# A hybrid decoder layer on eight cores: tenth ring slot, memory attention by pairs, output projection in halves

**Profiler page.** The page is one execution under the profiler, slowest core; times in us unless marked ns, Lnnn a source line. Parts: engine busy times, 40 slices in busy tenths (PEclk is TensorE's granted clock), DMA queues, the critical chain, the costliest instruction groups (busy, mean ns, idle before and its releaser), DMA issues.

```text
span 599.2 us, 7559 instructions; the slowest of 8 cores (594.2 to 599.2 us)
## 1 busy us (share of the span) xinstructions
PE 579.4 (97%) x3250; PEld 426.0 (71%) x3250; DVE 270.1 (45%) x346; ACT 171.8 (29%) x232; POOL 116.2 (19%) x72
## 2 busy tenths in 40 slices
PE   5899999999999999999999999999999999999995
PEld 5578888888888888888888887647867357544442
DVE  2837544445354354354353433892942442132213
ACT  4724322123122222232222311662025332122111
POOL 2689996000000000000000000526810000000000
PEclk7889999999999999999999999999999999999998
DMA  7996223123232232231212322496459999999990
GB/s 198 329 321 215 94 72 140 72 85 126 70 125 86 71 140 71 86 125 70 72 70 71 140 71 91 185 290 212 169 184 341 313 337 342 339 345 322 331 341 21
DMA packets 18164, 106.14 MB, mean 177 GB/s; under 512 B 2769, under 2 KB 3921, under 8 KB 6098
## 3 DMA queue, kind: packets, MB, share of 16 engines
q1 hardware_dynamic: 18128, 105.65, 52.2%
q10 hardware_dynamic: 2, 0.00, 0.0%
HBM read 105.38 MB, written 0.26 MB: 176 GB/s over the span
## 4 chain that ended last, share of the span: by engine, by line
PE 93%; DVE 3%; DMA 2%; ACT 1%; issue 1%; SPq 0%; ACTq 0%
PE bank L1201 22%; PE bank L1202 22%; PE bank L1203 22%; PE bank L1208 15%; PE bank L1219 6%; PE bank L1243 2%; DMA hT<-in_xT 2%; PE bank L1220 1%; DVE n_lo L830 1%; PE bank L1266 1%; PE bank L1267 1%; DVE w_lo L1173 1%; ACT n_hi L466 0%; DVE o_r L826 0%; PE bank L1256 0%
## 5 line engine op out<-in xcount | busy, mean ns | idle before, releaser
L1201 PE MATMUL bank<-n_hi,w_hi 128*128 128x512 f32 x384 | 153.0, 398 | 8.2 <-DVE w_lo L1173 8.2
L1202 PE MATMUL bank<-n_lo,w_hi 128*128 128x512 f32 x384 | 151.6, 395 | 0.0
L1203 PE MATMUL bank<-n_hi,w_lo 128*128 128x512 f32 x384 | 151.3, 394 | 0.0
L814 DVE TENSOR_TENSOR w_lo<-w_raw,w_hi 128x2048 fp32r<-128x2048 f32 (+1 forms) x37 | 83.3, 2255 | 34.2 <-ACT w_hi L456 34.2
L1201 PEld LDWEIGHTS bank<-n_hi,w_hi 128*128 128x128 f32 x384 | 73.2, 191 | 25.7 <-issue 10.2
L456 ACT ACTIVATE w_hi<-w_raw 128x2048 fp32r<-128x2048 f32 (+1 forms) x37 | 68.6, 1860 | 71.2 <-PE bank L1203 68.1
L1203 PEld LDWEIGHTS bank<-n_hi,w_lo 128*128 128x128 f32 x384 | 73.4, 191 | 15.5
L1202 PEld LDWEIGHTS bank<-n_lo,w_hi 128*128 128x128 f32 x384 | 73.4, 191 | 15.3 <-issue 0.2
L1201 PE MATMUL bank<-h_hi,w_hi 128*128 128x512 f32 x176 | 68.7, 390 | 1.7 <-issue 1.7
L1203 PE MATMUL bank<-h_hi,w_lo 128*128 128x512 f32 x176 | 68.5, 389 | 0.0
L1202 PE MATMUL bank<-h_lo,w_hi 128*128 128x512 f32 x176 | 68.5, 389 | 0.0
(11 more groups left out here) (214 smaller groups left out, 662.9 us busy)
## 6 DMA issues: line engine op xcount, KB each, us to landing
w_raw<-in_weights SPq DMA_DIRECT2D x94, 1024.0 KB, 13.7
hT<-in_xT SPq DMA_DIRECT2D x4, 512.0 KB, 9.6
w_raw<-in_weights SPq DMA_DIRECT2D x4, 256.0 KB, 9.0
memT_raw<-in_memT SPq DMA_DIRECT2D x1, 1024.0 KB, 23.4
w_raw<-in_weights SPq DMA_DIRECT2D x2, 512.0 KB, 3.6
mem_raw<-in_mem SPq DMA_DIRECT2D x1, 1024.0 KB, 10.6
const<-in_constants SPq DMA_DIRECT2D x1, 416.5 KB, 12.4
out_yT<-y SPq DMA_DIRECT2D x1, 256.0 KB, 2.6
```

Of the source, the lines that this page charges most:

```text
L814: dve.tensor_tensor(w_lo[s][:, 0:w], w_raw[s][:, 0:w], w_hi[HI_SLOT[n]][:, 0:w].bitcast(F32), ALU.subtract).then_inc(w_lo_dve, 1)
L1201: pe.matmul(dst, w[0], x[0], start=first, stop=False)
L1202: pe.matmul(dst, w[0], x[1], start=False, stop=False)
L1203: return pe.matmul(dst, w[1], x[0], start=False, stop=last)
```

**Starting point.**

| | us |
|---|---|
| median of 3 runs | 599.86 (599.39 to 613.11) |
| the profiled execution | 600.94 |
| its span on the slowest core (core 1) | 599.2 |
| spans of the eight cores | 594.2 to 599.2 |

**Computes.**

```python
def reference(...):
    h = h + 0.5 * swiglu_ffn(rms_norm(h, ffn1_norm), ffn1_w_gu, ffn1_w_down)       # width 2816
    h = h + hybrid_mixer(rms_norm(h, mix_norm), ...)     # convolution and differential attention
    h = h + memory_cross_attention(rms_norm(h, xattn_norm), rms_norm(mem, mem_norm), w_xq, w_xkv, w_xo)
    h = h + 0.5 * swiglu_ffn(rms_norm(h, ffn2_norm), ffn2_w_gu, ffn2_w_down)
    return rms_norm(h, final_norm)

def memory_cross_attention(h, mem_n, w_xq, w_xkv, w_xo):     # 4 heads of 256, 256 memory tokens
    q = (h @ w_xq).reshape(bsz, seq, X_HEADS, X_HEAD_DIM)
    k, v = jnp.split(mem_n @ w_xkv, 2, axis=-1)
    s = jnp.einsum("bshd,bmhd->bhsm", q, k) * (X_HEAD_DIM ** -0.5)
    p = jax.nn.softmax(s, axis=-1)
    o = jnp.einsum("bhsm,bmhd->bshd", p, v)
    return o @ w_xo
```

**Modification.** The ring has ten slots for nine. `v`, `xk` and `mem_sqs` move from the residual's place (`TR`, 56 to 72 KB) to `H + 16 KB`, so both 8 KB halves of `TR` take weight tiles once `own_copied` and `xg_lo_done` are counted; `o_r`, `conv_y`, `ln_r`, `op_b`, `u_win`, `pos_i` move onto places that are dead. `down1` waits for each bank by itself. The memory attention is done pair by pair, the fillers are gone, the banks of `xv`, the turned weights and the mix change with it. `down2` tiles are cut so that all chunks of output half 0 come first; half 0's copy, fold, addition, squares and reduction go into the stream, and the squares of half 1 are summed by TensorE without VectorE's reduction.

```diff
@@ banks @@
-    return {"q": 0, "out": 2, "xq": 4, "xv": 6, "xo": 2, "down2": 2}[kind] + b
+    return {"q": 0, "out": 2, "xq": 4, "xv": 4, "xo": 2, "down2": 2}[kind] + b
-MIXED_BANK = (6, 7, 2, 3, 4, 5, 0, 1)
+MIXED_BANK = (4, 5, 6, 7, 0, 1, 2, 3)
-SLOTS = 9
+SLOTS = 10
-RAW_BUFFERS += [(AT["q", 1] + 0.5, N_TILES)]
-
-RAW_BUFFERS += [(AT["xk", 3] + 0.5, N_TILES)] * 2 + [(AT["xk", 3] + 0.7, N_TILES)]
+RAW_BUFFERS += [(AT["conv_a", 0] + 0.5, N_TILES)] * 2
+
+RAW_BUFFERS += [(AT["xk", 3] + 0.5, N_TILES), (AT["xk", 3] + 0.7, N_TILES)]
@@ load @@
-                elif s == SLOTS + 9:
+                elif s in (SLOTS + 9, SLOTS + 10):
                     sp.wait_ge(own_copied, 1)
                     sp.wait_ge(xg_lo_done, 2 * DC)
-                elif s in (SLOTS + 10, SLOTS + 11):
+                elif s == SLOTS + 11:
                     sp.wait_ge(xs_done, 2)
@@ scalar, xk and down2 @@
-                    if i:
+                    if i in (1, 2):
                         xk_copy(i - 1)
                     if i == 3:
-                        xk_copy(3)
                         load_table(ACT.Exp)
                         x_exps(0)
+                        xk_copy(2)
+                        xk_copy(3)
                         pT_copy(0)
-                    if i == FC // 2 - 1:
+                    if i == 7:
+                        own_square(2, 0)
+                    elif i == FC // 2 - 1:
                         copy_rows("down2", 1, n)
-                        own_square(2, 0)
                         own_square(2, 1)
                         own_root(2)
@@ vector, k 0, xk and down2 @@
                     turn_query()
+                    dve.wait_ge(q_done, 4)
                     sum_taps(0)
                     if i == 3:
+                        x_maximum(0)
+                        xk_copy(2)
+                        x_fold(0)
                         xk_copy(3)
-                        x_maximum(0)
-                        x_fold(0)
+                        pT_copy(0)
                         x_maximum(1)
-                        pT_copy(0)
                         x_fold(1)
-                    if i == FC // 2 - 1:
+                    if i == 5:
                         copy_rows("down2", 0, n)
+                    elif i == 7:
                         add_own(2, 0, 0.5)
+                        own_reduce(2, 0)
+                        own_gain(2, 0)
+                    elif i == FC // 2 - 1:
                         add_own(2, 1, 0.5)
-                        own_reduce(2, 0)
-                        own_reduce(2, 1)
-                        own_gain(2, 0)
                         own_gain(2, 1)
@@ tensor, mix @@
+            def mix(p, chunks):
+                heads = slice(p * P, (p + 1) * P)
+                for j in chunks:
                     for t in range(MT):
-                        last = halved(bank[:, MIXED_BANK[j], 0:M], mem_raw[:, t, j * P:(j + 1) * P],
-                                      pT[:, t, :], t == 0, t == MT - 1)
-                    last.then_inc(mm_done, 1)
+                        last = halved(bank[:, MIXED_BANK[j], heads], mem_raw[:, t, j * P:(j + 1) * P],
+                                      pT[:, t, heads], t == 0, t == MT - 1)
+                    if p:
+                        last.then_inc(mm_done, 1)
@@ tensor, down1 @@
-                    else:
-                        pe.wait_ge(hT_ready, DC * g + HALF * half)
                     pe.wait_ge(h_lo_done, c1)
                     for j in range(HALF):
+                        if (g, half) != (0, 0):
+                            pe.wait_ge(hT_ready, DC * g + HALF * (half - 1) + j + 1)
@@ tensor, xk 3 @@
-                        fold_query(3)
+                        rows_copied("xk", 4)
                         x_scores(0)
+                        fold_query(2)
+                        fold_query(3)
+                        x_turn(0)
                         x_scores(1)
-                        x_turn(0)
-                        keep_halves_busy(9, 0)
+                        pe.wait_ge(pT_act, 1)
+                        pe.wait_ge(pT_dve, 1)
+                        mix(0, range(0, 5))
                         x_turn(1)
-                        keep_halves_busy(7, 0)
-                        mix()
+                        mix(0, range(5, 6))
+                        pe.wait_ge(pT_act, 2)
+                        pe.wait_ge(pT_dve, 2)
+                        mix(0, range(6, 8))
+                        mix(1, range(DC))
@@ tensor, down2 @@
-                    pe.wait_ge(gu_hidden, i + 1)
-                    for b in range(2):
-                        for k in range(2):
-                            c = 2 * i + k
-                            last = own_product(bank[:, rows_bank(("down2", b)), :], c, hid[:, c, :],
-                                               own_cols(n, k * D + b * 4 * P, 4 * P), FC)
+                    for k in range(4):
+                        b, c = divmod(4 * i + k, FC)
+                        if b == 0:
+                            pe.wait_ge(gu_hidden, c // 2 + 1)
+                        if k == 2 and i == 6:
+                            fold_rows("down2", 0)
+                        last = own_product(bank[:, rows_bank(("down2", b)), :], c, hid[:, c, :],
+                                           own_cols(n, k * 4 * P, 4 * P), FC)
                     last.then_inc(w_used, 1)
                     if i == FC // 2 - 1:
-                        fold_rows("down2", 0)
                         fold_rows("down2", 1)
-                        own_sums(2)
+                        pe.wait_ge(own_parts, 5)
+                        pe.wait_ge(own_sq, 6)
+                        sum_over_partitions(bank[:, 0, 0:OWN], [sq_parts[:, 0, :]] + [squares[:, c, :] for c in range(4, DC)]
+                                            ).then_inc(own_stat, 1)
```

More of the change, by code:

```diff
@@ L234, in hybrid_layer @@
         gained = at("gained", E + 4 * KB, [P, DC, OWN])
+        o_r = at("o_r", E + 4 * KB, [P, HEADS, OWN])
+        conv_y, ln_r = at("conv_y", E + 8 * KB, [P, CC, OWN]), at("ln_r", E + 9 * KB, [P, OWN])
         squares = at("squares", E + 6 * KB, [P, DC, OWN])
@@ L259, in hybrid_layer @@
         q_rows, q_raw = at("q_rows", top[0], [P, T]), at("q_raw", top[0] + 2 * KB, [P, HEADS, OWN])
+        op_b = at("op_b", top[0] + 2 * KB, [P, DC, OWN])
         aT = more("aT", [P, HEADS, TT, OWN])
@@ L265, in hybrid_layer @@
         pos_f = h_own[0:1, :, :].rearrange("p c q -> p (c q)")
-        pos_i = at("pos_i", top[0], [1, T], I32)
-        op_b = more("op_b", [P, DC, OWN])
-        u_win = more("u_win", [P, CC, CW])
-        sq_parts, own_r = at("sq_parts", top[0], [P, 2, OWN]), at("own_r", top[0] + 512, [P, OWN])
-        conv_y = more("conv_y", [P, CC, OWN])
-        ln_r = more("ln_r", [P, OWN])
+        pos_i = at("pos_i", norms_at, [1, T], I32)
+        u_win = at("u_win", norms_at, [P, CC, CW])
+        sq_parts, own_r = more("sq_parts", [P, 2, OWN]), more("own_r", [P, OWN])
         ring = 222 * KB - 8 * KB * (SLOTS + 1)
@@ L276, in hybrid_layer @@
         raw_at = [ring + 8 * KB * (1 + s) for s in range(SLOTS)] + [HI + 16 * KB, HI, HI + 8 * KB]
-        raw_at += [0, 16 * KB, 24 * KB, H, H + 8 * KB, norms_at, TR + 8 * KB, ring, TR, 8 * KB]
+        raw_at += [0, 16 * KB, 24 * KB, H, H + 8 * KB, norms_at, TR + 8 * KB, TR, ring, 8 * KB]
         hi_at = [HI, HI + 8 * KB, HI + 16 * KB]
@@ L542, in pT_copy @@
                 act.wait_ge(mem_col_r, 1)
-                act.activation(pT[:, 0, p * P:(p + 1) * P], bank[:, 6, p * P:(p + 1) * P], ACT.Copy,
+                act.activation(pT[:, 0, p * P:(p + 1) * P], bank[:, 2, p * P:(p + 1) * P], ACT.Copy,
                                scale=mem_col[:, 0:1]).then_inc(pT_act, 1)
@@ L967, in pT_copy @@
                 dve.wait_ge(xp_turned, p + 1)
-                dve.tensor_scalar(pT[:, 1, p * P:(p + 1) * P], bank[:, 7, p * P:(p + 1) * P], mem_col[:, 1:2], None,
+                dve.tensor_scalar(pT[:, 1, p * P:(p + 1) * P], bank[:, 3, p * P:(p + 1) * P], mem_col[:, 1:2], None,
                                   ALU.mult).then_inc(pT_dve, 1)
@@ L1321, in keep_busy @@
                     pe.matmul(bank[:, to, 0:P], ones[:, :], ones[:, :], start=True, stop=True)
-            def keep_halves_busy(times, to):
-                for _ in range(times):
-                    halved(bank[:, to, 0:P], ones, ones[:, :], True, True)
             def x_turn(p):
@@ L1331, in x_turn @@
                 for t in range(MT):
-                    last = halved(bank[:, 6 + t, p * P:(p + 1) * P], xp[:, p, t * P:(t + 1) * P], xfold[:, p, :],
+                    last = halved(bank[:, 2 + t, p * P:(p + 1) * P], xp[:, p, t * P:(t + 1) * P], xfold[:, p, :],
                                   True, True)
                 last.then_inc(xp_turned, 1)
-            def mix():
-                pe.wait_ge(pT_act, 2)
-                pe.wait_ge(pT_dve, 2)
-                for j in range(DC):
```

(13 more changed lines are left out.)

11 lines of the change are left out of this document (5 added, 6 removed).

**Effect.** The edit hardly moved the run time (-0.37%).

The change took 598.53 us (median of 14 runs), the kernel before 601.05 beside it (14 runs); the ratio is 0.9963, with a 95% interval of 0.9953 to 0.9974. A second chip gave 597.92 (10 runs) and 0.9957 (0.9941 to 0.9973). (Some executions of every kernel here were slowed on one die or both; ratios leave them out, and in a profile such cores are read only up to the point, past 512 us, from which their clock was lower.)

The account below looks back on a forecast made before the run. The prediction took TensorE's stream as the bound, with DMA also full from about 440 us. Terms 1.28 + 1.65 + 0.13 = 3.06 us gave 596.8 from the median 599.86; it said 597.0, range 594.8 to 600.0.

Parts of the forecast that it names:

- Part 1: Last two `down1` tiles of the first FFN: waits by bank remove two waits, less VectorE's late diagonal; gain 1.28 us.
- Part 2: Memory attention by pairs without fillers: 19.0 us instead of 20.66, with 1.55 idle before the first turn; gain 1.65 us.
- Part 3: `down2` by output halves: 0.57 us more in the stream, the root behind the last product 0.7 earlier; net gain 0.13 us.
- the rival that the start hides the gain: Start of the run: the slowest core is set by its first 30 us, which the change leaves; 599.5 us, chance 0.12.
- Part 4: Weight places: two more tiles loaded before 440 us; worth 0 alone, but keeps the other parts' gains from being lost.
- The clock rival: Memory attention: idling without fillers drops TensorE's clock to half, costing 1.6 us; gain 1.5, time 598.5, chance 0.13.
- Weight loads: Attention mix: halving chunks to 128 columns costs an estimated 3.1 us in weight loads; gain 0, 600 us, chance 0.05.
- `mem` late: Load of `mem` before the attention lands 6.3 us later, at 479.2, and TensorE waits: 5.8 lost, 602.7 us, chance 0.04.

Follow-up runs that it names:

- the run with the places alone: The kernel before with only the change's places for weight tiles (tenth ring slot, both halves of the residual's place): 601.18 us, ratio 1.0002.
- The run with fewer places: The change with nine ring slots again and only one extra place for weight tiles until `xk` 3: 598.29 us, ratio 0.9962 to the kernel before.
- the kernel before again: The kernel before, unedited, profiled once more for its transfers: 144.8 us for the full stretch of transfers, where its first profile had 146.8.
- the new pauses away as well: The change with the old number of weight places, the diagonal made earlier, and maximum and table load ahead of row copies: 596.05 us, 0.9924 to the kernel before.
- one place fewer than before: The change with the old number of weight places, and the ninth ring slot empty behind the first `conv_a` tile: 598.42 us, 0.9975 to the kernel before.
- the kernel without fillers: The kernel before without the two fillers (3.50 us) around the memory attention's second turn: no ratio, median 615.66 us.

**Why the prediction came out as it did.**

**The size.** The sum was 3.06 us and the stages give 3.07. That they agree so closely is luck in part: terms within parts 1, 2 and 3 missed both ways, as told below. The forecast of 597.0 missed the median by 1.5 us for two other reasons. The three runs shown put before at 599.86, the ten of the larger set that the ratio uses at 600.6. And the pair's ratio, 0.9963, is 2.2 us (1.6 to 2.8), so the 3.07 of the stages lies outside it. What is missing is mostly not in the cores' spans: the slowest core's was 595.8 us in the mean of the twelve runs of the change that this ratio uses, and before's, recorded beside the other runs on other chips, 598.7 to 598.8, which is 2.9 to 3.0 more. The time around the span was 2.4 us with the change, and 1.8 to 1.9 before. On the second chip the gain was 3.1 us by the span and 2.7 by time. So the rival that the start hides the gain (0.12) took some 0.2 us of it at most, as far as spans from different chips can tell; why the time around the span is longer stays open.

**Part 1** (1.28): 1.25 measured. Both of its terms were too small and offset each other: the two waits took 2.21 rather than 1.98, and the new pause before `spread` 0.96 rather than 0.70. By the start times, a pause that the row gives as 0.83 moves this stream by 1.11: products 0.39 long start 0.23 apart (0.16 of overlap is lost), the one behind the first comes 0.08 later than usual, and the dozen after it lose 0.04 together. The 0.72 at `spread` with 0.24 of the same kind is the 0.96.

**Part 2** (1.65): 1.66, and 19.00 us from the first score to `xv` as worked out, but by two misses that offset each other. The turn began 7.34 us behind the start, not 7.5, so the pause ahead of it took 1.40 us of the stream, not 1.55. (The row shows 1.23, as it counts from the last fold's modelled end, 0.17 behind the point where the next product was due.) And the stretch from the turn to `xv` took 11.66 us, not 11.5.

**Part 3** (0.13): 0.16, from 0.64 lost (0.57 expected) and 0.80 gained (0.70).

**Part 4** had the step that failed. Its worth by itself, 0, was right, and the run with the places alone shows it. Wrong was that it keeps parts 1 to 3 from being lost, "which on core 5 would be all but 0.2 us", and ahead of it that a TensorE 3 us earlier "would wait for weights". The run with fewer places kept the whole gain. I had held a gain summed over the kernel against a slack read at its end, in one execution. Of the 3.07 us, 2.21 fall before `n_own`, and the full stretch of transfers starts 55 us behind that, when v's first tile releases its place: it moves along, and it moves back with the 0.96 lost at `spread`. From that release to the last tile's use TensorE took 148.6 us before and 147.6 with the change, so 1.0 us is what it gained on the transfers. And core 5's 0.2 us was that execution: in the kernel before again the least of six cores was 2.8. With the new pauses away as well it is 2.1 us, and 1.8 was still left. The value of the two tiles is reserve: with one place fewer than before five cores wait, and an execution with transfers as slow as the 146.8 us would leave an estimated 0.9 us in the mean of the cores without them (147.6 - 146.8), so that a core like core 5 there would wait. Part 4 also charged 3.16 us for a tile, where the table gives 3.2 to 3.3.

**The clock rival** (0.13) fell for the change: stage C is 45.57 to 45.59 on every core of six profiles that have its attention in full, 48 cores, at 1.00. Its mechanism is real, as the kernel without fillers shows. The prediction's price for it, 1.6 us, was measured at 1.68. What the Trainium skill says in "TensorE: Matmul & The Clock Gate", section "What's actually happening", that the clock follows how busy the array was, agrees with the rows of the five cores where it fell; on the other three the same pauses left it at 1.00.

**Weight loads** (0.05) fell: 0.43 us for a half chunk, as the row of the turn had it. By the ratio of 81 to 56 ns from the Trainium skill, "TensorE: Matmul & The Clock Gate", section "Back-to-back issue gap", the half chunk would have taken an estimated 0.62 us; no stage here shows that, and the measurement decides.

**`mem` late** (0.04) fell by the landing at 470.9 (469 expected). Its mechanism and the 2.3 us from landing to sum are right (2.2), but its price lacked the clock behind so long a pause: on core 5 stage C grew by 9.38, 2.1 us more than the pause's 7.25.

**What to carry to other kernels.**

A stream that gets shorter moves everything that its releases start: hold a gain against a transfer's slack only from the point where the transfers are released (1.0 of 3.07 us here), read both from that point, and read the slack in more than one execution (1.9 and 3.8 us here, for one kernel). When a wait is taken out, the engine that ended it is late at the next meeting point; look there at once for work of that engine that can stand behind the result instead of ahead of it (0.96 and 1.11 us here for two moves of a line or two). Fillers that keep the clock could be replaced by real work in another order, on all 48 cores seen; taken out alone they gained 1.07 us on three cores and lost 0.6 on five.

**What the runs showed of the hardware that I had not expected.**

- Two pauses of 1.46 and 0.55 us, with the eight products of a turn between them, were followed by some 3.3 us at the half clock on five of eight cores and by none on three; one of 1.23 us (with one of 0.38 before it) by none on 48.
- A pause costs the stream more than its row shows: 1.11 us for a row of 0.83 and 0.96 for one of 0.72 where products of 512 columns run back to back, and 1.40 for a row of 1.23 among products of 64 and 128 columns.
- With all eight cores loading, 42 to 45 tiles of 1 MB and `mem` moved at 3.2 to 3.3 us each in all kernels of the table; two executions of one kernel differed by 2 us over 145.
